# The first two jobs of a feed-forward, interleaved tile by tile

## The chip, the cores and the metric

The kernel runs on one core of one Trainium2 chip. The metric is the device time of one execution in microseconds; the kernel before takes 3462.26 us (median of three runs, 3461.78 to 3463.97).

## The reference

Two transformer blocks follow each other on a sequence of 512 tokens with 1024 features, in float32. The first has two layers of a feed-forward, three mixers and another feed-forward; the second has attention, a gated delta rule and cross attention, and ends with the feed-forward that matters here:

```
x = x + _rms_norm(c, g_cross_post[l])
f = _swiglu(_rms_norm(x, g_ffn_pre[l]), w_gate_up[l], w_down[l])
x = x + _rms_norm(f, g_ffn_post[l])

def _swiglu(h, w_gate_up, w_down):
    gu = h @ w_gate_up
    return (jax.nn.silu(gu[..., :D_FF_2]) * gu[..., D_FF_2:]) @ w_down
```

The norm divides each token by the root of the mean square of its features. The kernel multiplies the weights with `x * gain` and divides the products by that root afterwards, so the products can begin before the root is known.

## The kernel before, in words

Everything is kept with features on the 128 partitions and the 512 tokens along the free axis; `x` has 8 tiles (`KT = 8`) of 128x512. A *job* is one product of 128 output features: 8 weight blocks of 128x128 against 8 input tiles. For precision weights and inputs are split in a high and a low part, and each block takes three matmuls (L526 high by high, L527 low by high, L528 high by low), 24 in a job, summed in PSUM bank `ps[0]` for even jobs (slot 0) and `ps[1]` for odd ones (slot 1).

Each slot has one raw weight buffer and one pair of split buffers. SP loads `raw` in halves (L429), once GpSimd has signalled `lo_done` for the weights before it. ScalarE makes `w_hi` from it (L1188; `pump(s)` is the two halves of slot s, each of which waits for the raw half and for the job that used the split buffer before, `job_half` and `job_done`), and GpSimd makes `w_lo` (L451). The jobs, their weights and their refills run in a fixed order written out by hand on each engine; semaphores tie the engines together.

Ahead of the last feed-forward the norm of the cross attention's output is applied. TensorE sums its squares (L588), ScalarE takes the root (`deviation_columns`, L1211), VectorE forms the reciprocal (L2128) and four diagonal blocks (L2130), and TensorE spreads them over all partitions (L594). VectorE then goes through the 8 tiles: scale (L2099), add to `x` (L2100), and one tile later the low part `u_lo` (L2089). ScalarE follows in `prepare_tile`: squares of the tile into `T` (L1549), high part `u_hi` (L1550).

TensorE's job 0 of the feed-forward waits for each tile's `u_lo`, multiplies it, and then adds the tile's squares over the partitions into `ps[7]` (L533, a float32 product with ones, two matmuls in the trace). Job 1 follows, without waits for tiles. After the last square product ScalarE takes the root (`deviation`, L1207), VectorE the reciprocal (`reciprocal_rms`, L1804) and with it scales job 0's bank (L1809), which frees `ps[0]` (`evac[0]`); job 1's bank follows. The next pair's job 0 waits for `evac[0]`, then go pairs of jobs without any further wait on TensorE: 6 pairs for gate and up, 8 down jobs, then two more such parts of 8 pairs and 8 down jobs.

On ScalarE the feed-forward (`ffn`) begins with `pump(1)` (weights of job 1), then `deviation`, then `pump(0)` (weights of the third job), then the gate's Silu (L1215), which waits for `evac[0]`. All of this stands behind `prepare_tile` of the 8 tiles.

Of the kernel before, what the change touches and what calls it, by code (L numbers as in the profile page):

```python
# [15 lines left out]
P = 128  # L16
S = 512
D = 1024
KT = D // P
# [194 lines left out]
def build(nc, jobs, x_in, small_in, mem_in, pos_in, rel_in, lam_in, dft_in, hot_in, eye_in,  # L214
          window_in, chunk_in, swap_in, rows8_in, out):
    NJ = jobs.shape[0]
    with ExitStack() as ctx:
        def sb(name, shape, dt=F32):
            return ctx.enter_context(nc.sbuf_tensor(name, shape, dt))

        def sem(name):
            return ctx.enter_context(nc.semaphore(name))

        raw = sb("raw", [P, 2, KT * P])
        w_hi = sb("w_hi", [P, 2, KT * P], F32R)
        w_lo = sb("w_lo", [P, 2, KT * P], F32R)
        x = sb("x", [P, KT, S])
        u_hi = sb("u_hi", [P, KT, S], F32R)
        u_lo = sb("u_lo", [P, KT, S], F32R)
        m_hi = sb("m_hi", [P, KT, S], F32R)  # L230
        m_lo = sb("m_lo", [P, KT, S], F32R)
        T = sb("T", [P, 8, S])
        gr, sg, ur, hf, xsq, acc, std = (T[:, i] for i in range(7))
        rs = sb("rs", [P, S])
        ones = sb("ones", [P, P])
# [13 lines left out]
        ps = [banks[:, i] for i in range(8)]  # L249
# [4 lines left out]
        job_half = [sem(f"job_half{i}") for i in range(2)]  # L254
        lo_done = [sem(f"lo_done{i}") for i in range(2)]
        job_done = [sem(f"job_done{i}") for i in range(2)]
        evac = [sem(f"evac{i}") for i in range(2)]
# [248 lines left out]
        def _(pe):  # L506
            c = Count(FIRST)
# [4 lines left out]
            def job(s, hi, lo, ks=range(KT), ready=None, n=S, stat=False):  # L512

                pe.wait_ge(evac[s], c.take(f"evac{s}"))
                product(s, s, hi, lo, ks, ready, n, stat).then_inc(job_done[s], c.up(f"job{s}"))
                if stat is True:
                    statistic(n)
# [37 lines left out]
            def part_of_job(s, hi, lo, ks, ready, n=KT):  # L555

                if 0 in ks:
                    pe.wait_ge(evac[s], c.take(f"evac{s}"))
                for k in ks:
                    if k in (0, KT // 2):  # L560
                        pe.wait_ge(lo_done[s], c.next(f"lo{s}"))
                    pe.wait_ge(ready[0], ready[1] + (k + 1))
                    w = slice(k * P, k * P + P)
                    pe.matmul(ps[s][:, :], w_hi[:, s, w], hi[:, k], start=k == 0, stop=False)  # L564
                    pe.matmul(ps[s][:, :], w_lo[:, s, w], hi[:, k], start=False, stop=False)  # L565
                    last = pe.matmul(ps[s][:, :], w_hi[:, s, w], lo[:, k], start=False, stop=k == n - 1)  # L566
                    if k == KT // 2 - 1:
                        last.then_inc(job_half[s], 1)
                    if k == n - 1:
                        last.then_inc(job_done[s], c.up(f"job{s}"))  # L570

            def first_pair(hi, lo, n, ready):
# [3 lines left out]
                part_of_job(0, hi, lo, range(n - 1, n), ready, n)  # L576
                part_of_job(1, hi, lo, range(KT // 2, n), ready, n)

            def statistic(n=S, squares=acc, bank=7, columns=0):
                pe.wait_ge(acc_step, c.next("acc", 8))  # L580
                for t in range(columns):
                    pe.matmul(ps[bank][:, n + t:n + t + 1], squares[:, t * P:t * P + P], ones[:, 0:1], start=True, stop=True)
                pe.matmul(ps[bank][:, 0:n], ones[:, :], squares[:, 0:n], start=True, stop=True).then_inc(stat_done, c.up("stat"))
# [13 lines left out]
            def ffn(stat=True):  # L597
                ready = (u_ready, c.now("u"))
                c.up("u", 8)
                for part, n in enumerate(FF_PARTS):  # L600
                    if part == 0:
                        job(0, u_hi, u_lo, ready=ready, stat=stat)
                        job(1, u_hi, u_lo)
                    with c.loop(pe, n - (part == 0), PJOB):
                        job(0, u_hi, u_lo)
                        job(1, u_hi, u_lo)
                    first_pair(m_hi, m_lo, n, (m_ready, c.now("m")))
                    with c.loop(pe, 3, PJOB):
                        job(0, m_hi, m_lo, range(n))
                        job(1, m_hi, m_lo, range(n))  # L610
                    c.up("m", n)
# [550 lines left out]
            for i in range(4):  # L1162
                n = min(512, VEC_COLS - i * 512)
                mm = pe.matmul(ps[2 + i][0:10, 0:n], relb, hot[:, i * 512:i * 512 + n], start=True, stop=True)
# [9 lines left out]
        def _(act):  # L1174
            c = Count(FIRST)
# [14 lines left out]
            def pump(s):  # L1190

                split(s, 0)
                split(s, 1)
# [15 lines left out]
            def deviation_columns():  # L1209
                act.wait_ge(stat_done, c.next("stat"))  # L1210
                act.activation(std_columns, ps[7][:, 0:4], ACT.Sqrt, bias=eps[:, 0:1], scale=1.0 / D).then_inc(std_done, c.up("std"))  # L1211
# [17 lines left out]

                residual_tile(1, 7, gain)  # L1230

            def ffn(before, finish, pumped=False):
                for part, n in enumerate(FF_PARTS):
                    if part or not pumped:
                        pump(1)
                    if part == 0:
                        before()
                        deviation()
                    pump(0)
                    gate(gr, sg, 0, ACT.Silu)  # L1240
                    with c.loop(act, n - 1, {**AJOB, "silu": 1, "h": 1, "m_hi": 1}) as i:
                        pump(1)
                        upper(i)
                        skip(1)
                        pump(0)
                        gate(gr, sg, 0, ACT.Silu)
                    c.up("m", n)
                    pump(1)
                    upper(n - 1)
                    skip(1)  # L1250
                    pump(0)
                    if part < 2:
                        skip(0)
                        skip(1)
                        with c.loop(act, 3, AJOB):
                            pump(1)
                            pump(0)
                            skip(0)
                            skip(1)
                    else:  # L1260
                        finish()
# [221 lines left out]
            def second():  # L1483
                c.up("u", U_BEFORE)
                c.up("acc", ACC_BEFORE)

                act.dma_start(window, window_in).then_inc(tab2_in, 16)
                act.dma_start(swap, swap_in).then_inc(tab2_in, 16)
                act.dma_start(pos_i, bass.AP(pos_in.tensor, 0, [[0, P], [1, S]])).then_inc(tab2_in, 16)
                act.dma_start(rows8, rows8_in).then_inc(tab2_in, 16)  # L1490
                c.up("x", KT)
                deviation(eps_column=2)
                pump(0)
                skip(0)
                skip(1)
                pairs(1)
                act.wait_ge(angles_ready, 1)
                act.activation(cos, T[:, 1], ACT.Sin)
                act.activation(sin, T[:, 0], ACT.Sin).then_inc(tables_ready, 1)
                pairs(1)  # L1500
                window_attention()
                delta_net()
                pump(1)
                squares(0, 0)
                pump(0)
                squares(1, 1)
                with c.loop(act, 3, {**AJOB, "square": 2}) as i:
                    pump(1)
                    squares(0, i * 2 + 2)
                    pump(0)  # L1510
                    squares(1, i * 2 + 3)
                pump(1)
                deviation_columns()
                pump(0)
                c.up("job0")
                c.up("job1")
                for k in range(3):
                    pump(1)
                    pump(0)
                    prepare_m(k)  # L1520
                    c.up("job0")
                    c.up("job1")
                for k in range(3, 8):
                    prepare_m(k)
                memory_values()
                pump(1)
                deviation()
                pump(0)
                skip(0)
                skip(1)  # L1530
                cross()
                squares(0, 8)
                pump(0)
                squares(1, 9)
                with c.loop(act, 3, {**AJOB, "square": 2}) as i:
                    pump(1)
                    squares(0, i * 2 + 10)
                    pump(0)
                    squares(1, i * 2 + 11)
                deviation_columns()  # L1540
                for k in range(KT):
                    prepare_tile(k, "g_ffn_pre")
                ffn(lambda: None, last_squares)
                deviation_columns()

            def prepare_tile(k, gain):
# [214 lines left out]
            before = lambda: None  # L1761
# [919 lines left out]
```

## Time and profile before

| | |
|---|---|
| median of three runs | 3462.26 us |
| span of the profiled execution | 3454.9 us |
| that execution's own time | not given by the page |
| TensorE busy | 3365.1 us, 97% |
| VectorE, ScalarE, GpSimd busy | 43%, 39%, 44% |
| TensorE's share of the chain that ended last | 91% |
| mean granted clock of TensorE | 0.987 of full speed |

The span runs from the first to the last instruction of one execution; the medians also hold what lies around it. A busy TensorE is one with matmuls in flight, whatever their clock. The granted clock is given for a stretch as a share of 2.4 GHz; 0.50 is 1.2 GHz.

### The profile page before, as it was taken

The page shows a single profiled execution, that of the slowest core. Times are in us where ns is not written, and L with a number is a line of the kernel's source. Part 1 is how long each engine was busy: PE and PEld are TensorE (multiplying, and loading weights), DVE is VectorE, ACT ScalarE, POOL GpSimd, SP SyncE. Part 2 cuts the span into 40 slices and gives each one's busy share as a digit, 9 for nine tenths or more (in the row PEclk, how much of TensorE's full clock was granted, in tenths as well). Part 3 has the DMA queues.
Part 4 walks back from the last instruction along what each step waited for, and adds up shares of the span by engine and source line. Part 5 has one row for each costly group of instructions (what it writes and reads, how often), then busy time and mean ns, then how long its engine had stood idle before and what let it go on. Part 6 is the DMA issues. An engine that isn't in the chain of part 4 may idle for free.

```text
span 3454.9 us, 53014 instructions
## 1 busy us (share of the span) xinstructions
PE 3365.1 (97%) x16942; PEld 2752.9 (80%) x16942; DVE 1496.9 (43%) x2304; ACT 1335.4 (39%) x2352; POOL 1526.1 (44%) x1168
## 2 busy tenths in 40 slices
PE   8999999999999999999999999999998899999997
PEld 6888888788888888888887888888877786768886
DVE  4223623655322332236226553223587776342324
ACT  4323324654332343233245544323376334333332
POOL 4544543255454445444432554544432335235443
PEclk9999999999999999999999999999998999999998
DMA  3322322233232223223222322322311113123222
GB/s 122 109 97 94 120 82 68 81 101 99 95 107 97 97 96 109 97 96 118 88 71 69 107 97 94 110 97 95 95 62 61 46 50 105 50 74 109 97 95 79
DMA packets 174648, 314.11 MB, mean 91 GB/s; under 512 B 19057, under 2 KB 27249, under 8 KB 174392
## 3 DMA queue, kind: packets, MB, share of 16 engines
q1 hardware_dynamic: 163172, 298.09, 26.4%
q10 hardware_dynamic: 11348, 14.32, 1.6%
q8 instruction: 80, 1.31, 0.2%
q14 instruction: 48, 0.39, 0.0%
HBM read 310.10 MB, written 2.23 MB: 90 GB/s over the span
## 4 chain that ended last, share of the span: by engine, by line
PE 91%; DVE 4%; issue 2%; ACT 1%; POOL 0%; DMA 0%; ACTq 0%; DVEq 0%; POOLq 0%; SPq 0%
PE ps L526 25%; PE ps L528 24%; PE ps L527 24%; PE ps L566 2%; PE ps L564 2%; PE ps L565 2%; PE ps L547 1%; PE ps L737 1%; PE ps L549 1%; PE ps L548 1%; PE ps L752 1%; PE ps L903 1%; DVE x L2100 0%; PE ps L744 0%; PE ps L617 0%
## 5 line engine op out<-in xcount | busy, mean ns | idle before, releaser
L451 POOL TENSOR_TENSOR w_lo<-raw,w_hi 128x512 fp32r<-128x512 f32 x1120 | 1486.9, 1334 | 1799.0 <-ACT w_hi L1188 1794.6
L1188 ACT ACTIVATE w_hi<-raw 128x512 fp32r<-128x512 f32 x1120 | 692.1, 628 | 1262.6 <-PE ps L528 1161.3
L526 PE MATMUL ps<-u_hi,w_hi 128*128 128x512 f32 (+1 forms) x2902 | 1140.1, 393 | 9.3 <-DVE u_lo L2089 5.0
L528 PE MATMUL ps<-u_lo,w_hi 128*128 128x512 f32 (+1 forms) x2902 | 1125.3, 388 | 0.0
L527 PE MATMUL ps<-u_hi,w_lo 128*128 128x512 f32 (+1 forms) x2902 | 1124.8, 388 | 0.0
L526 PEld LDWEIGHTS ps<-u_hi,w_hi 128*128 128x128 f32 x2902 | 546.6, 188 | 133.8 <-issue 16.5
L527 PEld LDWEIGHTS ps<-u_hi,w_lo 128*128 128x128 f32 x2902 | 546.9, 188 | 112.7 <-issue 4.1
L528 PEld LDWEIGHTS ps<-u_lo,w_hi 128*128 128x128 f32 x2902 | 546.1, 188 | 112.6
L1809 DVE TENSOR_TENSOR T<-ps,rs 128x512 f32<-128x512 f32 x268 | 185.2, 691 | 732.2 <-PE ps L528 729.4
L526 PE MATMUL ps<-m_hi,w_hi 128*128 128x512 f32 x964 | 379.4, 394 | 2.5 <-POOL w_lo L451 1.9
L527 PE MATMUL ps<-m_hi,w_lo 128*128 128x512 f32 x964 | 375.2, 389 | 0.0
L528 PE MATMUL ps<-m_lo,w_hi 128*128 128x512 f32 x964 | 375.2, 389 | 0.0
L526 PEld LDWEIGHTS ps<-m_hi,w_hi 128*128 128x128 f32 x964 | 181.0, 188 | 45.2 <-issue 4.9
L1831 DVE SCALAR_TENSOR_TENSOR x<-ps,x 128x512 f32 x112 | 77.4, 691 | 321.5 <-PE ps L528 264.7
L527 PEld LDWEIGHTS ps<-m_hi,w_lo 128*128 128x128 f32 x964 | 181.0, 188 | 38.5 <-issue 1.6
L528 PEld LDWEIGHTS ps<-m_lo,w_hi 128*128 128x128 f32 x964 | 180.9, 188 | 37.8
L1826 DVE TENSOR_TENSOR T<-T 128x512 f32<-128x512 f32 x110 | 188.9, 1718 | 20.7 <-DVE T L1809 18.0
L1220 ACT ACTIVATE m_hi<-T 128x512 f32 (+1 forms) x130 | 82.2, 632 | 279.2 <-DVE T L1826 219.1
L1819 DVE TENSOR_TENSOR m_lo<-T,m_hi 128x512 f32 (+1 forms) x130 | 92.1, 709 | 114.0 <-ACT m_hi L1220 114.0
L1809 DVE TENSOR_TENSOR pt<-ps,rs 128x512 f32<-128x512 f32 (+1 forms) x83 | 57.1, 688 | 184.3 <-PE ps L528 183.7
L566 PE MATMUL ps<-m_lo,w_hi 128*128 128x512 f32 x252 | 98.0, 389 | 0.0
L564 PE MATMUL ps<-m_hi,w_hi 128*128 128x512 f32 x252 | 98.0, 389 | 0.0
(477 smaller groups left out, 3065.7 us busy)
## 6 DMA issues: line engine op xcount, KB each, us to landing
raw<-jobs SPq DMA_DIRECT2D x1120, 256.0 KB, 2.6
tab<-vec_dram ACTq DMA_DIRECT2D x8, 448.0 KB, 5.6
pt<-rows_dram ACTq DMA_DIRECT2D x9, 256.0 KB, 4.4
x<-x_in SPq DMA_DIRECT2D x4, 512.0 KB, 6.8
out<-x SPq DMA_DIRECT2D x8, 256.0 KB, 2.0
tab<-dft_in ACTq DMA_DIRECT2D x2, 901.0 KB, 4.8
pt<-share_dram ACTq DMA_DIRECT2D x4, 384.0 KB, 5.0
tab<-chunk_in ACTq DMA_DIRECT2D x1, 1024.0 KB, 5.1
```

Of the source, the lines that this page charges most:

```text
L451: pool.tensor_tensor(w_lo[:, s, w], raw[:, s, w], w_hi[:, s, w].bitcast(F32), ALU.subtract).then_inc(lo_done[s], 1)
L526: pe.matmul(ps[bank][:, 0:n], w_hi[:, s, w], hi[:, k, 0:n], start=k == ks[0], stop=False)
L527: pe.matmul(ps[bank][:, 0:n], w_lo[:, s, w], hi[:, k, 0:n], start=False, stop=False)
L528: last = pe.matmul(ps[bank][:, 0:n], w_hi[:, s, w], lo[:, k, 0:n], start=False, stop=k == ks[-1])
L564: pe.matmul(ps[s][:, :], w_hi[:, s, w], hi[:, k], start=k == 0, stop=False)
L566: last = pe.matmul(ps[s][:, :], w_hi[:, s, w], lo[:, k], start=False, stop=k == n - 1)
L1188: act.activation(w_hi[:, s, half_of(half)], raw[:, s, half_of(half)], ACT.Copy).then_inc(hi_done[s], 1)
L1220: act.activation(tile(m_hi, k), hf if src is None else src, ACT.Copy).then_inc(m_hi_done, c.up("m_hi"))
L1809: dve.tensor_tensor(dst, ps[s][:, :], rs[:, :], ALU.mult).then_inc(evac[s], c.up(f"evac{s}"))
L1819: dve.tensor_tensor(tile(m_lo, k), hf if src is None else src, tile(m_hi, k).bitcast(F32), ALU.subtract).then_inc(m_ready, c.up("m"))
L1826: dve.tensor_tensor(hf, sg, ur, ALU.mult).then_inc(h_done, c.up("h"))
L1831: dve.scalar_tensor_tensor(out=tile(x, k), in0=ps[s][:, :], scalar=scale, in1=tile(x, k), op0=ALU.mult, op1=ALU.add).then_inc(evac[s], c.u ...
```

## The change

TensorE's first two jobs of the last feed-forward become one loop over the tiles: for each tile the three matmuls of job 0, the three of job 1, then the tile's square product. On ScalarE job 1's conversion (`pump(1)`) goes ahead of the loop over `prepare_tile`, and the third job's conversion (`pump(0)`) goes ahead of `deviation`. The other feed-forwards are as before.

```diff
+            def pair_by_tiles(hi, lo, ready):
+                for s in range(2):
+                    pe.wait_ge(evac[s], c.take(f"evac{s}"))
+                for k in range(KT):
+                    for s in range(2):
+                        if k in (0, KT // 2):
+                            pe.wait_ge(lo_done[s], c.next(f"lo{s}"))
+                        pe.wait_ge(ready[0], ready[1] + (k + 1))
+                        w = slice(k * P, k * P + P)
+                        pe.matmul(ps[s][:, :], w_hi[:, s, w], hi[:, k], start=k == 0, stop=False)
+                        pe.matmul(ps[s][:, :], w_lo[:, s, w], hi[:, k], start=False, stop=False)
+                        last = pe.matmul(ps[s][:, :], w_hi[:, s, w], lo[:, k], start=False, stop=k == KT - 1)
+                        if k == KT // 2 - 1:
+                            last.then_inc(job_half[s], 1)
+                        if k == KT - 1:
+                            last.then_inc(job_done[s], c.up(f"job{s}"))
+                    pe.wait_ge(tile_squared, c.next("tile_squared"))
+                    mm = pe.matmul(ps[7][:, :], ones[:, :], T[:, k], start=k == 0, stop=k == KT - 1)
+                mm.then_inc(stat_done, c.up("stat"))
...
-                    if part == 0:
+                    if part == 0 and stat == "tiles":
+                        pair_by_tiles(u_hi, u_lo, ready)
+                    elif part == 0:
                         job(0, u_hi, u_lo, ready=ready, stat=stat)
                         job(1, u_hi, u_lo)
...
-            def ffn(before, finish, pumped=False):
+            def ffn(before, finish, pumped=False, paired=False):
                 for part, n in enumerate(FF_PARTS):
                     if part or not pumped:
                         pump(1)
+                    if part == 0 and paired:
+                        pump(0)
                     if part == 0:
                         before()
                         deviation()
-                    pump(0)
+                    if part or not paired:
+                        pump(0)
                     gate(gr, sg, 0, ACT.Silu)
...
                 deviation_columns()
+                pump(1)
                 for k in range(KT):
                     prepare_tile(k, "g_ffn_pre")
-                ffn(lambda: None, last_squares)
+                ffn(lambda: None, last_squares, pumped=True, paired=True)
```

## Rows read from the trace of the kernel before

**Rows 1.** The page: span and instructions.

```profile
span 3454.9 us, 53014 instructions
```

**Rows 2.** Busy time by stretch: us, PE, PEld, DVE, ACT, POOL busy, clock, DMA.

```profile
3085.00:3434.00 349.00, 348.24 (x1537) 288.00 (x1535) 108.17 (x119) 111.08 (x181) 171.32 (x130) 1.00 0.30 95
```

**Rows 3.** Waits of PE, 3060 to 3086 us: total, times, longest.

```profile
PE ps L526 <- DVE u_lo L2089: 5.0, 4, 4.0
```

**Rows 4.** Timeline, first tiles: start us, us, engine, instruction [idle before, releaser].

```profile
3062.39 0.75 DVE L2089 SCALAR_TENSOR_TENSOR u_lo<-x,small,u_hi 128x512 fp32r<-128x512 f32 x1
...
3063.29 0.77 PE L526 MATMUL ps<-u_hi,w_hi 128*128 128x512 f32 x1 [3.96 <-DVE u_lo L2089]
...
3064.56 0.75 DVE L2089 SCALAR_TENSOR_TENSOR u_lo<-x,small,u_hi 128x512 fp32r<-128x512 f32 x1
...
3066.73 0.75 DVE L2089 SCALAR_TENSOR_TENSOR u_lo<-x,small,u_hi 128x512 fp32r<-128x512 f32 x1
```

**Rows 5.** Timeline, PE: tile 7 of job 0, start of job 1.

```profile
3078.11 0.39 PE L527 MATMUL ps<-u_hi,w_lo 128*128 128x512 f32 x1
...
3078.57 1.02 PE L533 MATMUL ps<-T,ones 128*128 128x512 f32 x2
...
3079.67 0.40 PE L527 MATMUL ps<-u_hi,w_lo 128*128 128x512 f32 x1
```

**Rows 6.** Timeline: root, reciprocal, scaling; first matmul of the third job.

```profile
3079.63 0.69 ACT L1207 ACTIVATE T<-ps,eps 128x512 f32<-128x512 f32 x1 [1.94 <-PE ps L533]
...
3080.36 3.35 DVE L1804 RECIPROCAL rs<-T 128x512 f32<-128x512 f32 x1 [2.92 <-ACT T L1207]
...
3083.91 0.69 DVE L1809 TENSOR_TENSOR T<-ps,rs 128x512 f32<-128x512 f32 x1 [0.21 <-DVE rs L1804]
...
3084.89 0.40 PE L526 MATMUL ps<-u_hi,w_hi 128*128 128x512 f32 x1
```

**Rows 7.** Timeline: conversion of job 1's weights.

```profile
3076.56 1.14 ACT L1188 ACTIVATE w_hi<-raw 128x512 fp32r<-128x512 f32 x2
...
3077.26 2.56 POOL L451 TENSOR_TENSOR w_lo<-raw,w_hi 128x512 fp32r<-128x512 f32 x2 [25.00 <-ACT w_hi L1188]
```

**Rows 8.** Timeline: from the norm's root to the first tile.

```profile
3056.41 0.26 ACT L1211 ACTIVATE stats<-ps,eps 128x4 f32<-128x4 f32 x1 [0.66 <-PE ps L588]
...
3056.92 0.87 DVE L2130 TENSOR_SCALAR rs<-eye,stats 128x128 f32<-128x128 f32 x4
3057.26 2.08 PE L594 MATMUL ps<-rs,ones 128*128 128x128 f32 x8 [0.89 <-DVE rs L2130]
3059.37 0.69 DVE L2099 TENSOR_TENSOR pt<-pt,ps 128x512 f32<-128x512 f32 x1 [1.58 <-PE ps L594]
...
3060.88 0.63 ACT L1549 ACTIVATE T<-x 128x512 f32<-128x512 f32 x1 [4.21 <-DVE x L2100]
```

**Rows 9.** Timeline and line L2130 (ns min/median/max) at the norm before.

```profile
2893.46 2.94 DVE L2130 TENSOR_SCALAR rs<-eye,stats 128x128 f32<-128x128 f32 x4
2893.81 6.21 POOL L451 TENSOR_TENSOR w_lo<-raw,w_hi 128x512 fp32r<-128x512 f32 x5 [3.37 <-ACT w_hi L1188]
L2130 DVE TENSOR_SCALAR rs<-eye,stats x4: 280/795/1316, 2893.5 to 2895.1; 128x128 f32<-128x128 f32 x4
```

**Rows 10.** Line L594 from 3057 to 3060 us: ns min/median/max.

```profile
L594 PE MATMUL ps<-rs,ones x8: 421/421/582, 3057.3 to 3058.9; 128*128 128x128 f32 x8
```

**Rows 11.** Busy time and granted clock by stretch, columns as in rows 2.

```profile
2892.91:2895.13 2.22, 0.00 (x1) 0.00 (x0) 1.85 (x5) 2.18 (x5) 1.32 (x2) 1.00 0.05 16
2896.00:2899.40 3.40, 3.40 (x10) 2.62 (x9) 0.40 (x1) 0.63 (x1) 3.40 (x4) 0.50 0.60 193
2647.45:2652.67 5.22, 0.00 (x1) 0.01 (x1) 4.83 (x11) 3.78 (x5) 0.00 (x0) 0.77 0.00 0
2652.67:2657.06 4.39, 4.39 (x19) 3.65 (x20) 4.36 (x9) 2.55 (x5) 0.00 (x0) 0.50 0.00 0
3063.29:3066.65 3.36, 3.36 (x6) 2.04 (x7) 3.25 (x5) 1.58 (x3) 0.00 (x0) 0.50 0.00 0
```

## The prediction, made before the changed kernel ran

> **What bounds the kernel now.** I began with the page's span [rows 1], then asked where TensorE stands idle. From 3085 us to 3434 us it is busy 348.24 of 349.00 us at full clock [rows 2]: once the last feed-forward is past its first two jobs nothing waits, so whatever moves the start of its third job (job 0 of the second pair) moves the end by the same amount. The question is only when that job starts.
>
> Next, the list of TensorE's waits in the stage before: 5.0 us, all for `u_lo`, the longest 4.0 us ahead of the first tile [rows 3]. That is the idle time at which the change aims. The timeline shows how it comes about. VectorE finishes one `u_lo` tile each 2.17 us (3064.56 to 3066.73), and TensorE's own work on a tile is shorter [rows 4]: from L527 of tile 7 to L527 of the next job's first tile 1.56 us pass (3078.11 to 3079.67) [rows 5]: three products and the square product of two matmuls. The third job's first matmul comes at 3084.89 [rows 6]. Job 1 has begun at 3079.67 - 0.23 = 3079.44, 24 matmuls in 5.45 us, so one takes 0.227 and the square product 1.56 - 0.68 = 0.88.
>
> The reader should then see what stands *under* job 1. The last square product ends at 3079.44, too. From it hang the square root (3079.63, 0.69 us), the reciprocal (3080.36, 3.35 us) and the scaling of job 0's bank (3083.91, 0.69 us, to 3084.60) [rows 6]. Only then is `ps[0]` free for the third job. A released matmul starts about 0.15 us later (`u_lo` done at 3062.39 + 0.75 = 3063.14, matmul at 3063.29) [rows 4]. Chain: 5.16 + 0.15 = 5.31 us; job 1: 5.45 us. Job 1 hides the chain by a hair.
>
> **The change, part by part.** All times are those of the profiled execution, span 3454.9 us; the page gives no other time of that execution, so I add my difference to the median of the runs, 3462.26 us (7.4 us lie around the span).
>
> *The weights of job 1 ahead of the tiles.* Two ScalarE conversions and two GpSimd subtractions move from 3076.56 [rows 7] to right behind the square root at 3056.41 [rows 8]. ScalarE has 4.21 us free ahead of its first tile there [rows 8], so the conversions cost it nothing. The refill of that raw buffer, queued on SP behind `lo_done`, is issued some 20 us earlier, with nothing of the tiles behind it on that queue. But GpSimd now works beside VectorE's four diagonals (L2130), which are on the chain to the first tile. The trace has exactly this elsewhere: with the conversion right behind the same square root, GpSimd starts 0.35 us after the first diagonal and the four take 2.94 us [rows 9], against 0.87 us when alone [rows 8]; the slow ones last up to 1316 ns, about as long as one of GpSimd's subtractions [rows 9]. So the fourth ends at 3056.92 + 2.94 = 3059.86 instead of 3057.79. TensorE's eight L594 matmuls (2.08 us) [rows 8] no longer queue among themselves: after the fourth diagonal only two are left, 0.06 + 0.58 + 0.21 us by their longest and by the pace of the others [rows 10], and 0.04 us later L2099 starts, at 3060.75 instead of 3059.37. Every tile is **1.4 us** later. Bounds: 0 (GpSimd comes too late to disturb) and 1.4 (both its subtractions disturb); no gain, since a neighbour shortens no VectorE instruction. I take 1.4, from the row with the same distance.
>
> The Trainium skill (SBUF — State Buffer, section "Who interferes with whom") says that such VectorE and GpSimd instructions take a shared port pair for a whole instruction, and that the order of issue decides who is blocked. The rows fit that; by this rule, had all four diagonals come first, the first term would be 0 and the sum 5.8 us, not 7.2 us.
>
> *The two jobs by tiles.* A tile now costs 6 x 0.227 + 0.88 = 2.24 us at full clock, above VectorE's 2.17 us, so TensorE never waits after the first tile; eight are 17.9 us. The clock is at 0.50 in the first 3.36 us [rows 11]. Before, this was taken out of idle time; now it is paid in full, half of the stretch: 1.7 us if the stretch is as long again, 2.2 us if it is as the 4.39 us after another restart [rows 11], 3.4 us if it is the whole half-clock stretch there (the 0.77 over 5.22 us of idle time holds 2.4 us at half clock, with the 4.39 us 6.8). I take 2.0. First matmul to the end of the last square product: 19.9 us, against 3079.44 - 3063.29 = 16.15 us: **+3.75 us** (bounds +3.45 and +5.15). Job 1 is of course done by then.
>
> *What is late next.* The third job still needs `ps[0]`, and the chain of 5.31 us still starts at the last square product, which is now the last thing of the pair. Nothing of TensorE's lies over it: 5.31 us instead of job 1's 5.45 us, **-0.15 us**, all of it idle now. Queued behind that wait on TensorE is the whole rest.
>
> *The clock after that idle time.* After an idle time of 2.22 us elsewhere it was at 0.50 for 3.40 us, and after one of 5.22 us it was at 0.50 for the first 4.39 us of work [rows 11]. Such a stretch costs half its length: 0 (it doesn't fall), 1.7, 2.2, at most 3.4 (the whole stretch on work). I take **2.2**, from the row nearest to 5.3 us of idle time.
>
> *The third job's weights* are now converted between the tiles and the square root. The second half waits for job 0, which ends one product group and one square product (1.56 us) before the last square product; the two conversions together take 1.14 us and GpSimd starts 0.70 us after the first [rows 7], so the square root isn't held up, and GpSimd has done its part before `ps[0]` is free. Cost 0; without that cover 0.6 us, one conversion.
>
> Sum: 1.4 + 3.75 - 0.15 + 2.2 = 7.2 us. With all lows 3.3 us, with all highs 9.8 us. **Predicted 3462.26 + 7.2 = 3469.5 us.**
>
> **The rivals.**
> 1. *Disturbances absent* (no clock fall after the pair, or GpSimd leaves the diagonals alone). For it: the distance between GpSimd and the diagonals is fractions of a microsecond. Against it: both idle times of rows 11, one of them less than half as long, ended in a fall. Between +3.3 and +5.8 us, about 3466.9.
> 2. *Not slower: the chain is hidden or no longer needed.* If TensorE could run on after the pair, it would start the third job where the pair ends, at 3063.29 + 1.4 + 19.9 = 3084.6, 0.3 us before 3084.89; without the diagonals' delay 1.7 us before. 3460.6 to 3462.0. This decides if `ps[0]` is freed at the latest with the last square product. Against it: L1809 needs the reciprocal, that needs all eight squares, and the job waits for L1809 on the same bank. More than 0.2% is out of reach: from 3063.29 to 3084.89 are 21.6 us, 17.9 of them work at full clock, so 3.7 us could go at most.
> 3. *Both stretches of half clock long*: 1.4 + 5.15 - 0.15 + 3.4 = 9.8 us, 3472.1. For it: at 2652.67 the clock did not rise in the first 4.39 us of work; against it: the two others of rows 11 rose after 3.4 us.
> 4. *The conversion isn't ahead at all* (the raw weights land late, so GpSimd starts after the diagonals, and delays tile 0's second job): about the sum without the first term, +5.8 us, 3468.1. Against it: SP refills that buffer as soon as GpSimd has converted the weights before it, which happens before their job, the last one of the stage before, begins.
>
> **How the numbers follow.** 0.2% is 6.9 us, about what a measurement here can tell from no change. Chances: the forecast 0.70 (its own range 6.0 to 8.8 us, 0.65 of it beyond 6.9), rival 1 0.13, rival 2 0.04, rival 3 0.08, rival 4 0.05. Slower by over 0.2%: 0.70 x 0.65 + 0.08 = 0.53. Faster by over 0.2%: 0.01, for what I don't see, as no mechanism here gains 6.9 us. Within: the rest, 0.46. The range takes in the forecast's own range, most of rival 1 and most of rival 3: +4.2 to +9.6 us, 3466.4 to 3471.8.
>
> **What would show it.** In the changed trace: the four L2130 of this stage together near 2.9 us, and tile 0's first product some 1.4 us later; then no TensorE wait for `u_lo` but the first; the last square product ending 19 to 21 us after the first product; an idle TensorE of about 5.3 us, released by L1809 on VectorE; granted clock 0.50 in the first 3 to 5 us behind it; then no waits to the end. It is wrong if the third job starts within 1 us of the pair's end, if the clock holds, or if the rest after it is not one uninterrupted run.

## The result and the profile after

The changed kernel takes 3469.22 us (median of 20 runs, 3464.94 to 3474.46) against 3462.4 us of the kernel before on the same occasions: **+6.8 us**, a ratio of 1.0021 with a 95% interval of 1.0015 to 1.0027. Forecast was 3469.5 us in 3466.4 to 3471.8.

The profiled execution of the changed kernel has a span of 3464.9 us, 10.0 more than that of before. Not all of this is the change's: 4.0 us are there before the stage begins (its last matmul ahead of the norm ends at 3052.45 + 0.39 = 3052.84 before, at 3056.45 + 0.39 = 3056.84 after), in code that the change leaves as it was, and the end gives 1.6 back. In the traces of three experiments below that share this code the same matmul ends at 3057.10, 3059.15 and 3062.66 us, so it moves by more than that from one execution to another. So I measure from that matmul to the third job, and from there to the last matmul of the feed-forward. Of before, beside the rows already shown, two ends are needed:

```profile
3052.45 0.39 PE L528 MATMUL ps<-u_lo,w_hi 128*128 128x512 f32 x1
...
3432.85 0.39 PE L528 MATMUL ps<-m_lo,w_hi 128*128 128x512 f32 x1
```

The timeline of the changed kernel (columns as in rows 4; line numbers have moved: the conversion L1188 is now L1211, the two roots L1211 and L1207 are L1234 and L1230, the diagonals L2130 are L2157 and their spreading L594 is L615, L2099 is L2126, L2089 is L2116, L526, L527, L528 and L533 of the pair are L589, L590, L591 and L597, L1804 is L1831, L1809 is L1836; in the experiments they move by a few lines more, so there the names of the tiles tell what a line is):

```profile
3056.45 0.39 PE L528 MATMUL ps<-u_lo,w_hi 128*128 128x512 f32 x1
...
3060.41 0.26 ACT L1234 ACTIVATE stats<-ps,eps 128x4 f32<-128x4 f32 x1 [0.66 <-PE ps L609]
3060.57 1.14 ACT L1211 ACTIVATE w_hi<-raw 128x512 fp32r<-128x512 f32 x2
...
3060.91 2.92 DVE L2157 TENSOR_SCALAR rs<-eye,stats 128x128 f32<-128x128 f32 x4
...
3061.26 2.49 POOL L451 TENSOR_TENSOR w_lo<-raw,w_hi 128x512 fp32r<-128x512 f32 x2 [5.01 <-ACT w_hi L1211]
...
3064.72 0.69 DVE L2126 TENSOR_TENSOR pt<-pt,ps 128x512 f32<-128x512 f32 x1 [0.89 <-PE ps L615]
...
3068.64 0.77 PE L589 MATMUL ps<-u_hi,w_hi 128*128 128x512 f32 x1 [3.95 <-DVE u_lo L2116]
...
3086.36 1.02 PE L597 MATMUL ps<-T,ones 128*128 128x512 f32 x2
...
3088.60 1.02 PE L597 MATMUL ps<-T,ones 128*128 128x512 f32 x2
...
3089.66 0.69 ACT L1230 ACTIVATE T<-ps,eps 128x512 f32<-128x512 f32 x1 [0.85 <-PE ps L597]
...
3090.37 3.35 DVE L1831 RECIPROCAL rs<-T 128x512 f32<-128x512 f32 x1 [7.58 <-ACT T L1230]
3093.93 1.29 DVE L1836 TENSOR_TENSOR T<-ps,rs 128x512 f32<-128x512 f32 x2 [0.21 <-DVE rs L1831]
...
3094.76 0.59 PE L526 MATMUL ps<-u_hi,w_hi 128*128 128x512 f32 x1 [5.14 <-DVE T L1836]
...
3444.42 0.39 PE L528 MATMUL ps<-m_lo,w_hi 128*128 128x512 f32 x1
```

The reader should see the four diagonals at 2.92 us beside GpSimd, where they took 0.87 [rows 8]; square products 2.24 us apart (3086.36 to 3088.60); and a third job that now waits 5.14 us, put down to VectorE's L1836, where it had waited for nothing [rows 6].

TensorE's waits in that stage, and its stretches (columns as in rows 2 and 3):

```profile
PE ps L526 <- DVE T L1836: 5.1, 1, 5.1
PE ps L589 <- DVE u_lo L2116: 4.0, 1, 4.0
```

```profile
3068.64:3074.50 5.86, 5.86 (x12) 3.96 (x13) 5.65 (x9) 3.08 (x6) 0.00 (x0) 0.50 0.00 0
3074.50:3089.60 15.10, 15.10 (x54) 9.71 (x52) 7.56 (x11) 5.89 (x10) 2.05 (x2) 1.00 0.06 17
3089.62:3094.76 5.14, 0.00 (x1) 0.01 (x1) 4.18 (x3) 2.07 (x3) 0.52 (x1) 1.00 0.14 51
3095.00:3098.40 3.40, 3.40 (x9) 2.61 (x9) 1.64 (x3) 1.85 (x4) 2.51 (x2) 0.50 0.04 10
3098.40:3444.00 345.60, 345.60 (x1526) 286.14 (x1526) 104.09 (x115) 109.22 (x177) 168.33 (x129) 1.00 0.30 96
```

The wait of 5.0 us for tiles is down to the one ahead of the first tile, as the change intends. What it removed, 1.0 us of idle time, is a fifth of what stands behind the pair instead. After the third job's start comes one stretch at half clock, then one run without a wait to the end.

In numbers: from the stage before to the third job 3084.89 - 3052.84 = 32.05 us before and 3094.76 - 3056.84 = 37.92 us after; from the third job to the last matmul 348.35 us before (3433.24 - 3084.89) and 350.05 us after (3444.81 - 3094.76). Together 7.57 us.

### The profile page after: what moved, and what is told of

It reads as the page before. It is cut to its first block, busy times and chain, and to the rows that moved or that the text cites. A ratio compares the mean times of both kernels' runs of the same rounds, so it can differ in the third digit from the quotient of the medians.

```text
span 3464.9 us, 53016 instructions
## 1 busy us (share of the span) xinstructions
PE 3365.9 (97%) x16942; PEld 2754.6 (79%) x16942; DVE 1497.0 (43%) x2304; ACT 1334.9 (39%) x2352; POOL 1524.1 (44%) x1168
## 4 chain that ended last, share of the span: by engine, by line
PE 91%; DVE 4%; issue 2%; ACT 1%; POOL 0%; DMA 0%; ACTq 0%; DVEq 0%; SPq 0%; POOLq 0%
PE ps L526 24%; PE ps L528 24%; PE ps L527 24%; PE ps L566 2%; PE ps L564 2%; PE ps L565 2%; PE ps L547 1%; PE ps L760 1%; PE ps L549 1%; PE ps L548 1%; PE ps L775 1%; PE ps L926 1%; PE ps L1042 0%; PE ps L767 0%; PE ps L640 0%
## 5 line engine op out<-in xcount | busy, mean ns | idle before, releaser
L1211 ACT ACTIVATE w_hi<-raw 128x512 fp32r<-128x512 f32 x1120 | 692.0, 628 | 1275.8 <-PE ps L528 1164.0
L526 PE MATMUL ps<-u_hi,w_hi 128*128 128x512 f32 (+1 forms) x2886 | 1130.7, 392 | 11.0 <-DVE T L1836 6.1
L528 PE MATMUL ps<-u_lo,w_hi 128*128 128x512 f32 (+1 forms) x2886 | 1118.5, 388 | 0.0
L527 PE MATMUL ps<-u_hi,w_lo 128*128 128x512 f32 (+1 forms) x2886 | 1118.2, 387 | 0.0
L526 PEld LDWEIGHTS ps<-u_hi,w_hi 128*128 128x128 f32 x2886 | 543.3, 188 | 131.4 <-issue 17.7
L528 PEld LDWEIGHTS ps<-u_lo,w_hi 128*128 128x128 f32 x2886 | 543.0, 188 | 111.7
L527 PEld LDWEIGHTS ps<-u_hi,w_lo 128*128 128x128 f32 x2886 | 543.3, 188 | 111.0 <-issue 2.9
L1836 DVE TENSOR_TENSOR T<-ps,rs 128x512 f32<-128x512 f32 x268 | 184.9, 691 | 736.7 <-PE ps L528 734.0
L526 PE MATMUL ps<-m_hi,w_hi 128*128 128x512 f32 x964 | 379.4, 394 | 3.4 <-POOL w_lo L451 2.9
L527 PE MATMUL ps<-m_hi,w_lo 128*128 128x512 f32 x964 | 375.2, 389 | 0.0
L528 PE MATMUL ps<-m_lo,w_hi 128*128 128x512 f32 x964 | 375.1, 389 | 0.0
L526 PEld LDWEIGHTS ps<-m_hi,w_hi 128*128 128x128 f32 x964 | 181.0, 188 | 46.1 <-issue 4.9
L527 PEld LDWEIGHTS ps<-m_hi,w_lo 128*128 128x128 f32 x964 | 181.0, 188 | 38.4 <-issue 1.6
L528 PEld LDWEIGHTS ps<-m_lo,w_hi 128*128 128x128 f32 x964 | 181.0, 188 | 37.8
L1836 DVE TENSOR_TENSOR pt<-ps,rs 128x512 f32<-128x512 f32 (+1 forms) x83 | 57.1, 688 | 184.5 <-PE ps L528 183.9
```

Of the source, the lines that this page charges most:

```text
L526: pe.matmul(ps[bank][:, 0:n], w_hi[:, s, w], hi[:, k, 0:n], start=k == ks[0], stop=False)
L527: pe.matmul(ps[bank][:, 0:n], w_lo[:, s, w], hi[:, k, 0:n], start=False, stop=False)
L528: last = pe.matmul(ps[bank][:, 0:n], w_hi[:, s, w], lo[:, k, 0:n], start=False, stop=k == ks[-1])
L1211: act.activation(w_hi[:, s, half_of(half)], raw[:, s, half_of(half)], ACT.Copy).then_inc(hi_done[s], 1)
L1836: dve.tensor_tensor(dst, ps[s][:, :], rs[:, :], ALU.mult).then_inc(evac[s], c.up(f"evac{s}"))
```

## The experiments

In this section "stage" is the time from the last matmul ahead of the norm to the third job's first matmul (32.05 us before, 37.92 us changed), "pair" that from the first product to the end of the last square product (16.15 and 20.82 us, the square product's second matmul taken at 0.43 us), and "rest" that from the third job's first matmul to the feed-forward's last (348.35 and 350.05 us). Single runs of a kernel spread over several microseconds (3464.9 to 3474.5 for the changed one), so where a term is under 2 us, the trace decides and not the median; each trace is one execution, and what it shows of the clock is that execution's. Ratios are to the kernel before on the same occasion, whose median was 3461.14 us each time; medians are compared by their distance from that.

**TensorE's old order with ScalarE's new one.**

```diff
-                    if part == 0 and stat == "tiles":
-                        pair_by_tiles(u_hi, u_lo, ready)
-                    elif part == 0:
+                    if part == 0:
                         job(0, u_hi, u_lo, ready=ready, stat=stat)
                         job(1, u_hi, u_lo)
```

> TensorE's order is that of before (job 0 with the square products, then job 1), ScalarE's order that of the change. The theory: the diagonals still take 2.9 us and all tiles are 1.4 us later, the third job starts without a wait for its bank, 33.4 us from the stage before (32.05 before, 37.9 changed), no fall of the clock behind job 1; median 1.4 us above before, 3463.8. The rival that the conversions' new places cost the most (the diagonals, and the third job's weights behind job 0): 36 us or more, 3468.

Measured: 3463.09 us, ratio 1.0008 (0.9999 to 1.0017). The stage takes 33.43 us (3057.10 to 3090.53), the rest 348.36 us. Its timeline:

```profile
3061.18 2.92 DVE L2155 TENSOR_SCALAR rs<-eye,stats 128x128 f32<-128x128 f32 x4
...
3061.53 2.49 POOL L451 TENSOR_TENSOR w_lo<-raw,w_hi 128x512 fp32r<-128x512 f32 x2 [5.02 <-ACT w_hi L1209]
...
3068.90 0.77 PE L526 MATMUL ps<-u_hi,w_hi 128*128 128x512 f32 x1 [3.95 <-DVE u_lo L2114]
...
3085.98 3.35 DVE L1829 RECIPROCAL rs<-T 128x512 f32<-128x512 f32 x1 [2.93 <-ACT T L1228]
...
3089.54 0.69 DVE L1834 TENSOR_TENSOR T<-ps,rs 128x512 f32<-128x512 f32 x1 [0.21 <-DVE rs L1829]
...
3090.53 0.40 PE L526 MATMUL ps<-u_hi,w_hi 128*128 128x512 f32 x1
```

The same chain is there, and L526 has no wait behind it: job 1 lies over it again. Of the loss 1.4 us belong to the conversions, the rest to TensorE's order. The slow start at half clock costs nothing in this order, since each tile leaves room to catch up: the clock was at 0.50 for 6.00 us after the first product here and for 3.36 us before [rows 11], and from there to the end of the last square product it is 16.16 us here and 16.15 before. The rival falls.

**The banks copied out unscaled.**

```diff
 # VectorE, ahead of the reciprocal
+                for s, dst in enumerate((gr, ur)):
+                    dve.wait_ge(job_done[s], c.next(f"job{s}"))
+                    dve.tensor_copy(dst, ps[s][:, :]).then_inc(evac[s], c.up(f"evac{s}"))
                 reciprocal_rms()
...
+                dve.tensor_tensor(gr, gr, rs[:, :], ALU.mult).then_inc(first_scaled, 1)
+                step(dve.tensor_tensor(ur, ur, rs[:, :], ALU.mult))
...
 # ScalarE, behind deviation
...
+                        pump(1)
+                        act.wait_ge(first_scaled, 1)
                     gate(gr, sg, 0, ACT.Silu)
...
```

> VectorE copies the pair's two banks out unscaled as soon as each job is done, which frees them, and scales the copies once the reciprocal is there; ScalarE converts the fourth job's weights ahead of the first Silu. The theory (the third job waits for its bank behind root, reciprocal and scaling): no idle time behind the pair, the third job starts within 0.3 us of the last square product, no fall of the clock; 5.1 us and 1.7 us go, median 3462.4, as before the change. The rival that the loss lies in the pair itself (2.24 us a tile against VectorE's 2.17, and half clock in its beginning): some 2 us at most go, 3467.

Measured: 3461.97 us, ratio 1.0004 (0.9995 to 1.0013). The stage takes 31.93 us, the rest 348.78 us. The timeline and the stretches of this kernel:

```profile
3093.63 1.38 DVE L2211 COPY T<-ps 128x512 f32<-128x512 f32 x2 [4.99 <-PE ps L591]
...
3094.12 1.02 PE L597 MATMUL ps<-T,ones 128*128 128x512 f32 x2
...
3094.58 0.80 PE L526 MATMUL ps<-u_hi,w_hi 128*128 128x512 f32 x1
...
3095.90 3.35 DVE L1840 RECIPROCAL rs<-T 128x512 f32<-128x512 f32 x1 [0.89 <-ACT T L1230]
```

```profile
3094.58:3443.36 348.78, 348.78 (x1538) 288.36 (x1536) 110.46 (x121) 113.17 (x183) 171.43 (x131) 1.00 0.30 96
```

The third job follows the last square product at once, while the reciprocal has yet to begin, and the clock stays at 1.00. The pair itself is as slow as in the changed kernel (20.50 us). So the wait for `ps[0]`, and the fall of the clock behind it, are the larger part of the loss, 6 us of stage (37.92 - 31.93) and over 1 us of rest (350.05 - 348.78); the rival, which put it into the pair, falls.

**Matmuls that nobody needs, behind the pair.**

```diff
                 mm.then_inc(stat_done, c.up("stat"))
+                for k in range(20):
+                    pe.matmul(ps[3][:, :], u_hi[:, 0, 0:P], u_hi[:, 1], start=True, stop=True)
```

> Twenty more matmuls, into a bank that nobody reads, fill some 4.6 us behind the pair's last square product; all else as changed. The theory: the third job still starts 5.3 us behind the last square product, released by VectorE, but the granted clock stays at 1.00 there and the stretch at half clock of 3.4 us goes: 1.7 us less from the third job's first matmul to the last of the feed-forward (348.3 instead of 350.0 us); median 3467.5. The rival that the clock is not the reason for the slower third job: 350.0 us again and 3469.2. If the added matmuls hold the third job up, it starts later than 5.5 us behind the last square product and the time goes up by as much.

Measured: 3467.9 us, ratio 1.0016 (1.0007 to 1.0025); stage 37.88 us, rest 348.45 us. Its two stretches, the wait and the rest:

```profile
3095.34:3100.48 5.14, 4.57 (x20) 3.41 (x20) 4.17 (x3) 2.07 (x3) 0.53 (x1) 1.00 0.14 51
3100.48:3448.93 348.45, 348.44 (x1536) 288.30 (x1536) 105.98 (x118) 111.31 (x181) 170.84 (x130) 1.00 0.31 95
```

The third job still starts 5.30 us behind the last square product and the clock holds: 1.6 of the rest's 1.7 us were the clock's. The median does not show it: it lies 6.8 us above before, as the changed kernel's did.

**The conversion behind the diagonals.**

```diff
                 deviation_columns()
+                act.wait_ge(diag_done, 8)
                 pump(1)
```

> ScalarE's conversion of job 1's weights waits until VectorE has made the four diagonals; all else as changed. The theory (the loss is three terms: disturbed diagonals 1.4 us, a chain of 5.3 us with nothing over it, a clock fall behind it): the four diagonals take 0.9 us again instead of 2.92, and from the last matmul of the stage before to the third job's first matmul it is 36.5 us instead of 37.9, give or take 1.0 for where the clock rises in the tiles; the idle time of 5.1 us and the fall behind it stay; median 1.4 us below the changed kernel, 3467.8. The rival that the early conversion costs nothing because TensorE has other waits ahead of the first tile: 37.9 us as before, 3469.2.

Measured: 3468.62 us, ratio 1.0027 (1.0017 to 1.0037). The stage takes 36.01 us, but not all of the 1.9 us are the diagonals': the first product comes 11.17 us behind the stage before (11.80 changed, 10.45 before), only 0.6 us earlier, and the pair takes 19.55 us, as the clock rose sooner. The timeline tells why:

```profile
3063.23 0.88 DVE L2158 TENSOR_SCALAR rs<-eye,stats 128x128 f32<-128x128 f32 x4
...
3064.84 2.49 POOL L451 TENSOR_TENSOR w_lo<-raw,w_hi 128x512 fp32r<-128x512 f32 x2 [6.29 <-ACT w_hi L1211]
3065.68 0.69 DVE L2127 TENSOR_TENSOR pt<-pt,ps 128x512 f32<-128x512 f32 x1 [1.58 <-PE ps L615]
...
3066.41 1.48 DVE L2128 SCALAR_TENSOR_TENSOR x<-pt,small,x 128x512 f32<-128x512 f32 x1
...
3070.32 0.76 PE L589 MATMUL ps<-u_hi,w_hi 128*128 128x512 f32 x1 [4.68 <-DVE u_lo L2117]
```

The diagonals are back at 0.88 us, but GpSimd now stands beside the first addition to `x`, which takes 1.48 us where it took 0.75. My expectation of 1.4 us was wrong by that. The rest takes 351.10 us in this trace, the clock being at 0.50 from 3094.0 to 3100.8 us, 1.0 us more than in the changed kernel's; the median shows no gain that it could tell. The stage lies within what was expected (36.5 us, give or take 1.0), but by the clock and not by the diagonals alone.

**The conversion ahead of the last squares.**

```diff
-                with c.loop(act, 3, {**AJOB, "square": 2}) as i:
+                with c.loop(act, 2, {**AJOB, "square": 2}) as i:
...
+                pump(1)
+                squares(0, 14)
+                pump(0)
+                pump(1)
+                squares(1, 15)
                 deviation_columns()
-                pump(1)
```

> ScalarE converts job 1's weights ahead of its last squares of the stage before, so that GpSimd is done before the diagonals; all else as changed. The theory (the first term is GpSimd beside VectorE on the chain to the first tile; put off behind the diagonals it only moved to the first addition to x, 1.48 us instead of 0.75): the diagonals take 0.9 us, the first addition 0.75 us, the first product comes 10.4 to 10.8 us behind the last matmul of the stage before (10.45 before, 11.8 changed), and the third job 36.5 us behind it, give or take 1.0 by the clock; median 1.2 us below the changed kernel. If it were the place of the conversions on ScalarE and not GpSimd, the first product would stay at 11.8 us or come later, as ScalarE's squares would be late.

Measured: 3466.42 us, ratio 1.0018 (1.0009 to 1.0027); stage 37.08 us; first product 10.93 us behind the stage before. GpSimd now meets VectorE's last sum of squares (L2126 here, L2095 before; the first row is of the kernel before):

```profile
3054.57 0.69 DVE L2095 TENSOR_TENSOR T<-T 128x512 f32<-128x512 f32 x1 [0.88 <-ACT T L1462]
...
3055.48 1.27 POOL L451 TENSOR_TENSOR w_lo<-raw,w_hi 128x512 fp32r<-128x512 f32 x1 [0.28 <-ACT w_hi L1211]
...
3056.31 0.98 DVE L2126 TENSOR_TENSOR T<-T 128x512 f32<-128x512 f32 x1 [0.78 <-ACT T L1488]
...
3057.35 1.35 PE L609 MATMUL ps<-ones,T 128*128 128x1 f32 x8 [2.67 <-DVE T L2126]
...
3059.24 0.88 DVE L2161 TENSOR_SCALAR rs<-eye,stats 128x128 f32<-128x128 f32 x4
...
3065.61 0.77 PE L589 MATMUL ps<-u_hi,w_hi 128*128 128x512 f32 x1 [3.95 <-DVE u_lo L2120]
```

L2126 takes 0.98 us where it took 0.69 before, and TensorE's sum starts 2.67 us behind the stage before instead of 2.48: 0.19 us is left of 1.35. Another 0.3 us is the clock, which fell to 0.50 within that sum (1.35 us, 1.05 in the changed kernel). The first product is a little later than expected for that; the first term is confirmed as GpSimd's.

**Matmuls that nobody needs, ahead of the first tile.**

```diff
 # pair_by_tiles, ahead of the tiles
+                for k in range(8):
+                    pe.matmul(ps[3][:, :], m_hi[:, 0, 0:P], m_hi[:, 1], start=True, stop=True)
```

> Eight more matmuls, into a bank that nobody reads, run in the idle time of 3.95 us ahead of the first tile; all else as changed. The theory (the pair pays the clock in full: 17.9 us of work at full clock, measured 20.8 with the first 5.86 us at 0.50): the clock rises up to 3.4 us earlier as seen from the first product, the pair takes 18.0 to 19.2 us, the third job starts 35.8 to 37.0 us behind the stage before instead of 37.9; median 1 to 2 us below the changed kernel. The rival that VectorE's 2.17 us a tile sets the pair's pace: the pair stays above 20 us whatever the clock.

Measured: 3467.5 us, ratio 1.0017 (1.0008 to 1.0026); stage 35.26 us, rest 351.08 us. Stretches: pair, wait, what follows.

```profile
3070.10:3088.16 18.06, 18.06 (x64) 11.91 (x64) 13.20 (x19) 8.96 (x15) 1.92 (x2) 1.00 0.04 15
3088.16:3093.46 5.30, 0.16 (x2) 0.01 (x1) 4.18 (x3) 2.07 (x3) 0.67 (x1) 0.88 0.14 49
3093.46:3099.10 5.64, 5.64 (x13) 4.44 (x14) 1.88 (x3) 2.22 (x5) 2.97 (x2) 0.50 0.18 62
```

At full clock the pair takes 18.06 us: TensorE's own 2.24 us a tile set its pace, and the clock cost the changed kernel 2.8 us there. Of that, 1.0 us came back as a longer stretch at half clock behind the wait. The rival falls, the pair being below 20 us. Two expectations were missed: the third job starts 35.26 us behind the stage before, not 35.8 to 37.0 (11.90 to the first product, 18.06 for the pair, 5.30 for the chain), and the median is 6.4 us above before, only 0.4 us below the changed kernel's 6.8 where 1 to 2 had been expected.

**All together.** The copied banks, the early conversion and the eight matmuls in one kernel; and the same with fourteen, and nine more behind the last matmul of the stage before.

> The early conversion, the copied banks and the eight matmuls together. The theory: no term of the loss is left and the waits among the tiles are gone, so the third job starts 10.5 + 18 to 19.2 us behind the stage before, 28.6 to 29.8 us (32.05 before, 37.9 changed), and the time is 2.2 to 3.4 us below before. The rival that job 1 under the chain had hidden all that there was to gain: 31.9 us as with the copied banks alone, and the time of before.

> As the three together, with nine more matmuls in the 2.48 us behind the last matmul of the stage before and fourteen instead of eight ahead of the first tile, to hold the clock from stage to stage. The theory: if it holds, the pair takes 17.9 us, the third job starts 28.5 us behind the stage before, and the time is up to 0.8 us below that of the three together. The rival: the added matmuls meet a clock at 0.50 all the same, fourteen of them then last 6.0 us, longer than the idle time, and the first product comes 2 us later: 30.5 us.

Measured: 3458.53 us, ratio 0.9993 (0.9984 to 1.0002), stage 28.26 us, rest 348.79 us; with the further matmuls 3456.33 us, ratio 0.9988 (0.9979 to 0.9997), stage 27.40 us, rest 348.77 us. Stretches of the second: to the first product, the pair, the rest.

```profile
3054.07:3063.83 9.76, 7.45 (x39) 5.78 (x39) 6.54 (x13) 4.96 (x8) 1.84 (x2) 1.00 0.25 85
3063.83:3081.87 18.04, 18.04 (x65) 12.11 (x65) 14.54 (x21) 8.96 (x15) 1.90 (x2) 1.00 0.04 15
3081.87:3430.24 348.37, 348.37 (x1537) 288.10 (x1535) 110.05 (x121) 113.17 (x183) 171.05 (x131) 1.00 0.27 96
```

The clock is at 1.00 throughout, the third job starts at once, and the stage is 4.65 us shorter than before (32.05 - 27.40): the interleaving is worth having once nothing hangs from its last square product. Not all of it is the interleaving's: 0.69 us lie ahead of the first product (10.45 before, 9.76 here), and 3.96 from there to the third job (21.60 before, 17.64 here). The old order with the same additions was not run; its job 0 gains nothing from the clock, as it took 16.16 us after 6.00 us at half clock and 16.15 after 3.36, but it might have had the 0.69. The stage of the first of the two came 0.3 us below its range. That of the second came 1.1 us lower than expected: at full clock the spreading of the diagonals (L617) takes 1.16 us where it took 2.08 [rows 8], so the first product comes 9.76 us behind the stage before. Its median is 2.2 us below the first one's, where 0.8 at most had been expected; single runs of either spread over 8 us and more. The interval of the second lies below 1, so it is faster than the kernel before, by 0.12%; that of the first does not exclude 1.

## Why the prediction was right, term by term

| term | forecast | measured | from |
|---|---|---|---|
| GpSimd beside the diagonals | +1.4 | +1.35 | first product 11.80 behind the stage before, 10.45 before; 1.38 of stage with the old order |
| the pair | +3.75 | +4.67 | 20.82 - 16.15; half clock for 5.86 us |
| chain instead of job 1 | -0.15 | -0.15 | 3094.76 - 3089.46 = 5.30, against 5.45 |
| the clock behind the wait | +2.2 | +1.70 | 350.05 - 348.35 |
| sum | +7.2 | +7.57 in the profile, +6.8 in the medians | |

All four steps are as described. The experiments bear on each: with the conversion ahead of the last squares the diagonals are back at 0.88 us, with the eight matmuls the pair loses its 2.8 us at half clock, with the copied banks or the old order the wait for `ps[0]` goes, and with the twenty matmuls the clock behind it holds. *What is late next* was the step that mattered: the wait for `ps[0]` cannot be seen in the waits of before, only as the 0.15 us by which job 1 outlasts root, reciprocal and scaling.

Two sizes were off, in opposite directions. I took 2.0 us for the clock at the pair's start; it was at 0.50 for 5.86 us after the first product, 2.9 us of loss, and the rest fits: 17.9 + 2.9 = 20.8. Behind the wait I took the 4.39 us of the row with the nearest idle time; it was 3.40, as after a shorter one [rows 11]. That the sum is within 0.4 us is in part luck: the two errors, +0.9 and -0.5 us, go against each other. The changed kernel's median, 6.8 us, lies below the 7.57 us of its one profile; how long the clock stays low differs from trace to trace (3.4 to 6.8 us at the same wait, none to 3.1 us of it within the wait and 3.4 to 5.6 us of it on work), and why stays open. It fell in all four traces in which TensorE stood idle for those 5.14 us.

One reading of the prediction was wrong, without weight in the sum: the 7.4 us between span and median do not lie around the span. In every run on record with both numbers the time is 1.7 to 1.9 us above the span, so the profiled execution of before took some 5.6 us less than the median one.

Of the rivals, the one in which the chain is hidden became a kernel of its own with the copied banks: it took the time of before within the noise. The rival had 0.3 to 1.7 us less than before; measured were 0.8 us more on that occasion (ratio 1.0004, 0.9995 to 1.0013), which cannot tell the two apart. The place from which it decides was named rightly: the bank must be free by the last square product. The 3.7 us that it put as the most that could go was a little low: the last kernel gained 3.96 us from the first product to the third job, which starts 0.40 us ahead of the end that I count for the last square product.

The sentence of the Trainium skill on the shared ports (SBUF — State Buffer, section "Who interferes with whom") held in all three places where GpSimd was put: the four diagonals lost 2.05 us, the third and the fourth taking 1.30 us each beside subtractions of 1.27 and 1.26 us; an addition with two SBUF inputs lost 0.73 us and a sum of two SBUF tiles 0.29 us, each to a subtraction of 1.27 us that was under way. What the prediction made of it, a first term of 0 with all diagonals first, did not come out: the subtractions then met the addition, and the first product still came 0.72 us later than before.

## What to carry to other kernels

Before work is moved out of the end of a stage, ask what hangs from the stage's last result and what now lies over that: work behind a reduction may be a cover, not a delay. When the cover must go, cut the chain first; here a copy of 0.69 us that frees the bank was enough. And an engine off the critical path that is put into a gap can slow the one that makes the gap: here by 2.05, 0.73 or 0.29 us, by the place.

## What had not been expected of the hardware

After the first product of the stage the clock stayed at 0.50 for 5.86 us in the changed kernel, for 3.36 us at the same place before [rows 11], and with the old order again for about 6 (it rose at 3074.9, the first product at 3068.90). Nor does an idle time of one length always end in a fall, as the prediction took from rows 11. At the norm before, whose code all these kernels share, TensorE stood idle for 2.22 us in each trace; behind it the clock was at 0.50 for 3.40 us in the trace of before, not at all in that of the changed kernel, and for the whole of the next 6 us with the three changes together. The next 6 us, of the changed kernel and of the three together:

```profile
2902.30:2908.30 6.00, 6.00 (x30) 5.13 (x31) 3.26 (x5) 1.91 (x4) 6.00 (x5) 1.00 0.51 165
...
2899.66:2905.66 6.00, 6.00 (x16) 4.85 (x17) 1.27 (x2) 1.20 (x3) 4.93 (x4) 0.50 0.48 172
```

So such differences come without any change of the code at that place, and they are as large as the terms that were to be measured. A few matmuls without use in the idle time ahead took the slow start out: with eight the pair ran at 1.00 from its first product, and the first product came 11.90 us behind the stage before, 11.80 without them.
